# A hybrid decoder layer on eight cores: conditioning weights by column blocks, first-position products on VectorE, x loaded ahead of the weights

## The chip, the cores and the metric

The kernel runs on the 8 cores of one Trainium2 chip, as one program on every core. The metric is device time in microseconds of the slowest core. No core talks to another: each takes 2 of the 16 sequences. Within a core there are five engines with a queue of instructions each: TensorE (PE; PEld is its weight load), VectorE (DVE), ScalarE (ACT), GpSimd (POOL) and SyncE (SP). They are ordered by hand, with semaphores. SP and POOL also issue the transfers: SP's go into the hardware queue (q1 in the profile), POOL's into the software queue (q0), and both queues are carried by the same 16 DMA engines. A transfer that changes the type on the way (float32 in memory, bfloat16 in SBUF) is issued by POOL.

## What is computed

```python
mod = silu(c) @ w_ada + b_ada                   # c: 16 x 1024, w_ada: 1024 x 3072
shift, scale, gate = split(mod, 3)
h = rmsnorm(x, g_pre) * (1 + scale) + shift     # x: 16 x 2048 x 1024, float32
gu, gv, gg, rq, rk, rv, rg = split(h @ w_in, 7) # w_in: 1024 x 3584, groups of 512 columns
# gMLP: per chunk of 128 positions and group of 128 columns
y_gmlp = gu * (tril(w_s) @ layernorm(gv) + b_s) * silu(gg)
# retention, 4 heads of 128: rotary on rq and rk, decayed causal scores in the chunk,
# a state of 128 x 128 per head carried from chunk to chunk
o = (rotary(rq) @ rotary(rk).T * decay) @ rv + rotary(rq) @ state
y_ret = groupnorm(o) * silu(rg)
out = x + gate * rmsnorm(concat(y_gmlp, y_ret) @ w_out, g_post)
```

## The kernel before

A core has 32 chunks of 128 positions by 1024 (`G`), 16 for each of its two sequences. For a chunk, x is loaded (`front`), its squares are summed on ScalarE (`sq`), the root is taken on POOL (`rs`), x is scaled to bfloat16 (`xs`) and transposed; scale and shift are put on the transposed tile (`hT_half`, one half on ScalarE and one on VectorE, for the first seven chunks). Then come seven projections of 8 matmuls each (`project`), named by their column group: gv, v, q and k (`qk_`), gg, rg, u. Around them stand the rotation (`rot_cos` and `rot_sin` on VectorE, `rot` on POOL), the transpose of q and k, the scores, the state (`kv`), the output of a head (`o_`), the two norms, the mixing, and the output projection (`out`) four chunks later.

The program has three parts. The **head** handles chunks 0 to 2 (`N0` = 3) with an order written out by hand, since the weights are only arriving: conditioning first, then the projections group by group, for three chunks each, as the groups land. The **loop** runs from `s` = 3 and handles one chunk in each turn; its first matmuls are gv of chunk 3, `project(b_gv(s), s, O_GV, "pe_gv")`. The **tail** handles the last chunks. In the loop `x_transpose` and `qk_transpose` and `y_transpose` are transposing transfers on SP; in the head they are done on PE, except that of q and k of chunk 2, `qk_transpose(2)` on SP.

In the head of the kernel before:

- POOL first issues the eight loads of w_ada (`L295`), each 128 rows of `w_ada` by 2048 columns (shift and scale), into four buffers; from the fifth on each waits for the matmuls of the one four before it. All eight must be in before any column of shift or scale is complete.
- SP loads x of chunk 0, waits for three and five of these blocks before x of chunks 1 and 2, and after the sixth loads the q and k columns of `w_in` in eight row blocks of 512 KB (`wq0` to `wq7`), float32.
- PE multiplies those eight blocks with the first position's h of both sequences in float32 (`first_q0k0`, `L497`), since the first position's score is taken from float32 values. VectorE casts the blocks to bfloat16 (`L1071`).
- POOL waits for `wq4` and then issues the five other groups of `w_in` (`L288`; v, gv, rg, gg, u, two transfers each), the gate columns of w_ada (`L361`, two) and the upper half of `w_out` (`L364`, one). The lower half comes through SP in four blocks (`wo`), scaled by ScalarE (`L801`).
- In the queue of SP, x of chunks 3 to 7 follows right behind the q and k blocks. Later stand: wait for gg's weights, two `wo` blocks, `qk_transpose(2)`, two more `wo` blocks, x again for the residual.

The order of ScalarE in the loop matters below. A turn `s` begins with

```python
xs(s + 2)
sq(s + 3)      # needs x of chunk s + 3
...
vh_(s)         # rg of this turn on PE waits for it
```

## Time and profile before

| | |
|---|---|
| Time, median of 3 runs | 628.28 us (627.36 to 651.39) |
| The profiled execution's own time | 628.4 us |
| Its span on the slowest core (core 6) | 626.9 us (the cores: 623.9 to 626.9) |
| Busy share in the span | PE 91%, DVE 66%, ACT 58%, POOL 49% |
| Granted TensorE clock of core 6, mean | 0.988 |
| Read from HBM, written | 64.19 MB, 16.78 MB |

Shares of busy time are means over stages with different limits, and the change touches the head alone. So the numbers to read are those of the first 120 us: when a queue was full, what landed when, and where PE began the loop.

### The profile page before, as it was taken

To read this page: it belongs to the slowest core of one execution; us is meant where nothing else is said; L and a number is where in the kernel's file an instruction comes from. 1 tells how busy PE (TensorE), PEld (TensorE's weight loads), DVE (VectorE), ACT (ScalarE), POOL (GpSimd) and SP (SyncE) were. 2 spreads that over 40 slices of the span, in tenths; PEclk is the share of its full clock that TensorE was granted. 3 is DMA by queue.
4 is the path that set the end of the run, shared out by engine and by line. 5 is a ranking of instruction groups with operands and counts; after the bars stand their busy time and mean duration, and the time that the engine had idled before them with its cause. 6 is when DMAs were issued, how large, how long until landed. Compare 5 with 4: busy or idle time off the path is not lost.

```text
span 626.9 us, 12822 instructions; the slowest of 8 cores (623.9 to 626.9 us)
## 1 busy us (share of the span) xinstructions
PE 572.4 (91%) x3266; PEld 277.1 (44%) x3266; DVE 414.8 (66%) x1197; ACT 362.0 (58%) x830; POOL 307.1 (49%) x472
## 2 busy tenths in 40 slices
PE   0159878999999999999999999999999999999995
PEld 0122333554544444444444444444444444444442
DVE  2026461786679666977778666966696668777656
ACT  2133234664766566677677667676667667765343
POOL 1115355244566555555455555555555555544441
PEclk9999998999999999999999999999999999999998
DMA  7999999743655675565765555555665745444214
GB/s 135 191 302 242 195 174 189 217 102 55 130 149 140 152 152 144 143 149 122 153 151 143 128 135 135 142 143 137 152 151 152 150 139 118 118 118 102 67 20 168
DMA packets 111728, 90.99 MB, mean 145 GB/s; under 512 B 89768, under 2 KB 95272, under 8 KB 111656
## 3 DMA queue, kind: packets, MB, share of 16 engines
q1 hardware_dynamic: 103640, 77.58, 48.7%
q0 software_dynamic: 8016, 12.58, 13.4%
q8 instruction: 29, 0.48, 0.3%
q14 instruction: 43, 0.35, 0.2%
HBM read 64.19 MB, written 16.78 MB: 129 GB/s over the span
## 4 chain that ended last, share of the span: by engine, by line
PE 76%; DVE 7%; DMA 5%; POOL 5%; issue 4%; ACT 2%; DVEq 0%; POOLq 0%; ACTq 0%
PE pr L419 22%; PE pq L486 15%; PE pq L419 15%; PE p L419 15%; DMA stage<-w_ada 5%; PE pq L497 3%; PE p L473 1%; PE pr L444 1%; PE p L466 1%; PE p L464 1%; ACT vh L761 1%; PE p L451 1%; POOL lnr L309 1%; DVE Bt L974 1%; DVE At L970 1%
## 5 line engine op out<-in xcount | busy, mean ns | idle before, releaser
L419 PE MATMUL pr<-w_in_sb,hT 128*128 128x512 bf16 x760 | 176.1, 381 | 0.5 <-ACT vh L761 0.4
L419 PE MATMUL p<-w_in_sb,hT 128*128 128x512 bf16 x520 | 123.5, 381 | 0.0
L419 PE MATMUL pq<-w_in_sb,hT 128*128 128x512 bf16 x512 | 118.5, 385 | 0.0
L419 PEld LDWEIGHTS pr<-w_in_sb,hT 128*128 128x128 bf16 x760 | 73.9, 98 | 92.3 <-issue 10.2
L486 PE MATMUL pq<-w_out_sb,yT 128*128 128x512 bf16 x464 | 105.0, 379 | 0.0
L1032 DVE TENSOR_TENSOR tmpz<-pq,gp 128x512 f32<-128x512 f32 x58 | 39.9, 690 | 93.9 <-ACT junk L795 93.7
L740 ACT ACTIVATE hT<-hT,shT,gsT 128x128 bf16<-128x128 bf16 x200 | 79.7, 494 | 0.0
L761 ACT ACTIVATE vh<-pr,lnb,lnr 128x128 f32<-128x128 f32 x120 | 45.2, 457 | 53.0 <-POOL lnb L311 53.0
L419 PEld LDWEIGHTS pq<-w_in_sb,hT 128*128 128x128 bf16 x512 | 49.3, 99 | 54.5 <-issue 2.4
L795 ACT ACTIVATE junk<-pq 128x512 bf16<-128x512 f32 x58 | 34.7, 598 | 64.4 <-PE pq L486 64.2
L486 PEld LDWEIGHTS pq<-w_out_sb,yT 128*128 128x128 bf16 x464 | 45.3, 98 | 54.9 <-issue 1.1
L419 PEld LDWEIGHTS p<-w_in_sb,hT 128*128 128x128 bf16 x520 | 48.4, 98 | 47.5 <-issue 0.8
L317 POOL TENSOR_TENSOR vln<-vh,lngB 128x512 bf16<-128x512 f32 x32 | 40.8, 1273 | 57.6 <-ACT vh L761 56.0
L306 POOL TENSOR_TENSOR lnr<-lnmv,eps 128x4 f32<-128x4 f32 x32 | 6.4, 201 | 123.1 <-DVE lnmv L932 123.1
L770 ACT ACTIVATE onb<-p,gnb,gnr 128x128 bf16<-128x128 f32 x128 | 48.1, 459 | 16.9 <-POOL gnb L335 16.8
L729 ACT ACTIVATE xsb<-xf,rstd 128x1024 bf16<-128x1024 f32 x32 | 36.9, 1156 | 15.0 <-POOL rstd L301 15.0
L342 POOL TENSOR_TENSOR y<-onb,srg 128x512 bf16<-128x512 bf16 x32 | 37.3, 1165 | 13.6 <-ACT onb L770 10.3
L723 ACT ACTIVATE junk<-xf 128x1024 bf16<-128x1024 f32 x32 | 34.0, 1062 | 14.4 <-DMA xf<-x 14.4
L325 POOL TENSOR_TENSOR qk<-At,Bt 128x512 bf16<-128x512 f32 x31 | 39.4, 1269 | 4.7 <-DVE Bt L974 4.6
L346 POOL TENSOR_TENSOR zr<-zra,neghalf 128x1 f32<-128x1 f32 x32 | 17.7, 552 | 48.7 <-DVE zra L1014 48.7
L326 POOL TENSOR_TENSOR qk<-At,Bt 128x512 bf16<-128x512 f32 x31 | 40.5, 1306 | 0.0
L959 DVE SCALAR_TENSOR_TENSOR y<-p,cpk_sb,ug 128x128 bf16<-128x128 f32 x124 | 35.0, 344 | 8.2 <-DVE ug L952 7.3
(146 smaller groups left out, 804.1 us busy)
## 6 DMA issues: line engine op xcount, KB each, us to landing
xf<-x SPq DMA_DIRECT2D x32, 512.0 KB, 4.9
xb<-x SPq DMA_DIRECT2D x29, 512.0 KB, 3.3
out<-xb SPq DMA_DIRECT2D x29, 512.0 KB, 5.4
w_in_sb<-w_in POOLq DMA_DIRECT2D x10, 512.0 KB, 29.3
stage<-w_ada POOLq DMA_DIRECT2D x8, 512.0 KB, 13.2
stage<-w_ada POOLq DMA_DIRECT2D x2, 1024.0 KB, 53.7
xb<-w_in SPq DMA_DIRECT2D x3, 512.0 KB, 11.6
gp<-w_in SPq DMA_DIRECT2D x2, 512.0 KB, 15.8
```

The lines of the kernel that those rows point to most:

```text
L317: e.tensor_tensor(out=vln[c % 2][:], in0=vh[:], in1=lngB[:], op=ALU.mult).then_inc(s_["pool_ln"], 1)
L325: e.tensor_tensor(out=q4[:, :, 0, :], in0=A4[:, :, 0, :], in1=B4[:, :, 0, :], op=ALU.subtract)
L326: e.tensor_tensor(out=q4[:, :, 1, :], in0=A4[:, :, 1, :], in1=B4[:, :, 1, :], op=ALU.add).then_inc(s_["pool_rot"], 1)
L342: e.tensor_tensor(out=y[g % 2][:, 512:1024], in0=onb[:], in1=srg[g % 2][:], op=ALU.mult).then_inc(s_["pool_yr"], 1)
L419: ins = e.matmul(ps, lhsT=hT[c % 3][:, k, :], rhs=w_in[:, k, col0:col0 + 512], start=(k == 0), stop=(k == 7))
L486: ins = e.matmul(b_z(c)[:, half * 512:(half + 1) * 512], lhsT=yT[c % 3][:, k * 128:(k + 1) * 128], rhs=w_out[:, k, half * 512:(half + 1) * ...
L729: e.activation(out=xsb[c % 2][:], in_=xf[c % 3][:], func=AF.Copy, scale=rstd[:, c % NX:c % NX + 1]).then_inc(s_["act_xs"], 1)
L740: ins = e.activation(out=hT[c % 3][:, k, :], in_=src, func=AF.Identity, scale=gsT[:, k, b:b + 1], bias=shT[:, k, b:b + 1])
L761: ins = e.activation(out=vh[:, qs], in_=b_gv(c)[:, qs], func=AF.Identity, scale=lnr[c % 2][:, q:q + 1], bias=lnb[c % 2][:, q:q + 1])
L770: ins = e.activation(out=onb[:, hs], in_=p7[:, hs], func=AF.Identity, scale=gnr[g % 2][:, h:h + 1], bias=gnb[g % 2][:, h:h + 1])
L959: ins = e.scalar_tensor_tensor(out=y[c % 2][:, qs], in0=b_mix(c)[:, qs], scalar=bsT[:, q:q + 1], in1=ug[:, qs], op0=ALU.add, op1=ALU.mult)
L1032: e.tensor_tensor(out=zbuf(c)[:, hs], in0=b_z(c)[:, hs], in1=gp[c // NCH][:, hs], op=ALU.mult).then_inc(s_["dve_zt"], 1)
```

## The change

- **Layouts.** The host lays out the weights anew. `w_ada` becomes eight column blocks: block k holds shift columns and scale columns 128k to 128k+127 for all 1024 rows, 128 partitions by 2048. The gate columns become a tensor of 128 by 8192, the q and k columns of `w_in` one of their own, and the other five groups each 128 partitions by 4096, so that a transfer reads 8 KB in a row per partition instead of 2 KB, and for the gate 16 KB instead of 4 KB. In SBUF `w_in` goes by group, then by row block.
- **Conditioning by blocks.** After block k of w_ada, 16 matmuls give shift and scale of 128 columns (`ada`). VectorE finishes them (`shift_scale`), puts them on the already transposed tiles of chunks 0 to 2 (`modulate`), and PE adds row block k to the q and k projections of all three chunks (`first_qk`). ScalarE casts the q and k weights.
- **First position.** VectorE multiplies each float32 block of the q and k weights with the first position's h and accumulates, for both sequences (`first_product`, 128x1024 float32, in the space of `w_out`). At the end 16 float32 matmuls with a selector sum over the partitions (`first_q0k0`), and one more sums the heads (`pe_s4`).
- **Loads.** SP issues x of chunks 0 to 2 and the eight q and k blocks without a wait. POOL waits for x of chunk 1 before its first w_ada block. It issues the w_in groups after `wq5`, and the upper half of `w_out` after the first-position matmuls. SP then issues x of chunk 3 and the constants; `qk_transpose(2)`; after gg's weights have landed x of chunk 4; after u's weights x of chunk 5, the four `wo` blocks, x of chunk 6, the residual's x of chunk 0 and x of chunk 7.
- **Order.** `rot` of chunks 0 to 2 have buffers of their own. `sq(4)` stands ahead of `hT_half(3)` on ScalarE, and `rt(4)`, which waits for it, ahead of `hT_half(3)` on VectorE; all four `wo` scalings are in the turn s = 3 of the loop.

```diff
 # SP, head
             front(0)
-            e.wait_ge(s_["pe_ada"], 3)
             front(1)
-            e.wait_ge(s_["pe_ada"], 5)
             front(2)
-            e.wait_ge(s_["pe_ada"], 6)
             for k in range(8):
-                load(wq_stage[k], win_d[k * 128:(k + 1) * 128, O_RQ:O_RQ + 1024], f"wq{k}")
-            load(cmask[:], cmask_d[:, :], "c1")
+                load(wq_stage[k], wqk_d[k * 128:(k + 1) * 128, :], f"wq{k}")
+                if k == 1:
+                    load(cmask[:], cmask_d[:, :], "c3")
+            front(3)
             load(wsTf[:], wsT_d[:, :], "c1")
             load(lngB[:], lng_d[:, :], "c2")
-            front(3)
+            qk_transpose(2)
+            e.wait_ge(d_["w_gg"], 32)
             front(4)
+            e.wait_ge(d_["w_gu"], 32)
             front(5)
+            for k in range(4):
+                load(wo_stage[k][:], wout_d[(4 + k) * 128:(5 + k) * 128, :], f"wo{k}")
             front(6)
+            load(xb[0][:], x_d[0:128, :], "xb0")
             front(7)
...
 # POOL, head
+            e.wait_ge(d_["x1"], 16)
+            wada(0)
+            wada(1)
             e.wait_ge(s_["dve_r0"], 1)
...
+            rs(0)
+            wada(2)
+            rs(1)
+            rs(2)
+            wada(3)
...
+            wada(7)
+            e.wait_ge(d_["wq5"], 16)
+            wload(O_RV, "w_rv")
+            wload(O_GV, "w_gv")
+            wload(O_RG, "w_rg")
+            wload(O_GG, "w_gg")
+            rot(0)
+            rot(1)
+            rs(3)
+            wload(O_GU, "w_gu")
+            rot(2)
             e.wait_ge(s_["pe_ada"], 8)
             for kk in range(2):
...
+                e.dma_start(out=gate_stage[:, kk * 4096:(kk + 1) * 4096], in_=wgate_d[:, kk * 4096:(kk + 1) * 4096]).then_inc(d_["gate"], 16)
+            e.wait_ge(s_["pe_q0"], 1)
             e.dma_start(out=w_out[:, 0:4, :], in_=wout_d[0:512, :].rearrange("(k p) c -> p k c", p=128)).then_inc(d_["w_o"], 16)
...
 # PE, head
+            x_transpose(0)
+            x_transpose(1)
+            ada(0)
+            x_transpose(2)
+            ada(1)
             for k in range(8):
...
+                first_qk(k)
+                if k + 2 < 8:
+                    ada(k + 2)
+            first_q0k0()
...
-            e.wait_ge(s_["dve_hT"], 4)
+            e.wait_ge(s_["dve_hT"], 1)
             y_transpose(1)
...
 # ScalarE, head: its end
             gg(2)
-            wo(0)
+            sq(4)
             hT_half(3)
-            wo(1)
             yT_(0)
+            xs(4)
             yT_(1)
+            sq(5)
...
 # VectorE, head
+            def first_product(k):
+                e.wait_ge(d_[f"wq{k}"], 16)
+                e.wait_ge(s_["dve_lq"], k + 1)
+                for b in range(NB):
+                    if k == 0:
+                        e.tensor_scalar(out=acc[b], in0=wq_stage[k], scalar1=Lq[:, k, b:b + 1], scalar2=None, op0=ALU.mult)
+                    else:
+                        e.wait_ge(s_["dve_acc"], NB * k + b - 1)
+                        e.scalar_tensor_tensor(out=acc[b], in0=wq_stage[k], scalar=Lq[:, k, b:b + 1], in1=acc[b],
+                                               op0=ALU.mult, op1=ALU.add)
...
             for k in range(8):
+                modulate(k)
+                first_product(k)
+                if k < 7:
+                    shift_scale(k + 1)
...
             ug_yg(0)
             ug_yg(1)
+            rt(4)
             hT_half(3)
             ug_yg(2)
+            rt(5)
```

## Rows read from the trace of the kernel before

**Rows 1.** The page: its first line, and the DMA row of the 40 slices.
```profile
span 626.9 us, 12822 instructions; the slowest of 8 cores (623.9 to 626.9 us)
...
DMA  7999999743655675565765555555665745444214
```

**Rows 2.** Windows: stretch, length, busy time by engine, granted clock, DMA share, GB/s.
```profile
5.00:10.00 5.00, 0.00 (x0) 0.00 (x0) 2.41 (x8) 1.99 (x4) 0.00 (x0) 1.00 0.92 186
...
60.00:65.00 5.00, 5.00 (x25) 2.25 (x23) 3.26 (x6) 3.23 (x4) 2.26 (x3) 1.00 1.10 150
...
105.00:110.00 5.00, 3.70 (x15) 1.68 (x16) 1.82 (x5) 2.57 (x5) 1.71 (x2) 0.66 1.09 163
...
120.00:125.00 5.00, 5.00 (x31) 2.52 (x30) 3.79 (x13) 3.44 (x9) 2.20 (x5) 1.00 0.43 172
```

**Rows 3.** DMA view, w_ada alone, 16 to 22 us: packets, MB, share.
```profile
q0 software_dynamic: 277, 1.00, 103.0%
```

**Rows 4.** DMA view, q and k weights alone, 37 to 42 us.
```profile
q1 hardware_dynamic: 501, 1.81, 104.3%
```

**Rows 5.** DMA view, w_ada beside q and k weights, 31 to 35 us.
```profile
q0 software_dynamic: 126, 0.46, 68.0%
q1 hardware_dynamic: 120, 0.43, 35.9%
```

**Rows 6.** DMA view, gate weights beside the transpose, 100:104 and 109:111; a later transpose alone, 128:131.
```profile
q0 software_dynamic: 355, 0.70, 96.1%
q1 hardware_dynamic: 358, 0.09, 17.1%
...
q0 software_dynamic: 184, 0.37, 107.3%
...
q1 hardware_dynamic: 1056, 0.26, 62.8%
```

**Rows 7.** Line L214 (transposes of q and k), then L364 (upper half of w_out).
```profile
L214 SPq DMA_TRANSPOSE qkT<-qk x29: 1232/1233/2204, 92.0 to 582.4; - x29
...
DMA to landing us min/median/max: 3.0/3.1/19.5
...
L364 POOL DMA_DIRECT2D w_out_sb<-w_out x1: 802/802/802, 54.4 to 54.4; - x1
...
DMA to landing us min/median/max: 62.4/62.4/62.4
```

**Rows 8.** Timeline of SP: start, length, queue, line, operation.
```profile
86.12 0.34 SPq L198 DMA_DIRECT2D wo_stage<-w_out  x1
...
92.02 2.20 SPq L214 DMA_TRANSPOSE qkT<-qk  x1
```

**Rows 9.** Timeline of PE, head's end and the loop's first turn.
```profile
106.30 0.58 PE L473 MATMUL p<-vln,wsTb 128*128 128x128 bf16 x4 [2.32 <-ACT gp L783]
...
114.29 1.89 PE L419 MATMUL pr<-w_in_sb,hT 128*128 128x512 bf16 x8
...
122.53 3.62 PE L419 MATMUL pr<-w_in_sb,hT 128*128 128x512 bf16 x16
```

**Rows 10.** Timeline of ACT and DVE: durations of the steps behind a chunk's x.
```profile
110.62 1.51 ACT L740 ACTIVATE hT<-p,shT,gsT 128x128 bf16<-128x128 bf16 x4 [3.05 <-PE p L410]
...
116.51 1.04 ACT L723 ACTIVATE junk<-xf 128x1024 bf16<-128x1024 f32 x1
117.45 0.19 ACT L723 ACTIVATION_READ_ACCUMULATOR junk<-xf 128x1 f32 x1
...
112.23 1.10 DVE L922 TENSOR_SCALAR hT<-p,gsT,shT 128x128 bf16<-128x128 bf16 x4
```

**Rows 11.** Lines L1041, L288 and L511: count, then ns min/median/max.
```profile
L1041 DVE SCALAR_TENSOR_TENSOR xb<-tmpz,zr,xb x28: 1273/1275/1285, 152.7 to 609.3; 128x1024 f32<-128x1024 f32 x28
...
L288 POOL DMA_DIRECT2D w_in_sb<-w_in x10: 750/774/877, 45.2 to 52.1; - x10
...
L511 PE MATMUL p<-sqs,ones_f x2: 352/352/352, 22.2 to 22.4; 128*128 128x2 f32 x2
```

More of the change, by code:

```diff
@@ new lines, in first_qk, with first_q0k0 @@
+            def first_qk(k):
+                e.wait_ge(s_["dve_hm"], k + 1)
+                e.wait_ge(s_["act_cast"], k + 1)
+                for c in range(N0):
+                    for half in range(2):
+                        ins = e.matmul(b_qk(c)[:, half * 512:(half + 1) * 512], lhsT=hT[c][:, k, :], rhs=w_in[:, O_RQ + half, k, :],
+                                       start=(k == 0), stop=(k == 7))
+                    if k == 7:
+                        ins.then_inc(s_["pe_k"], 1)
+            def first_q0k0():
+                e.wait_ge(s_["dve_acc"], 16)
+                for b in range(NB):
+                    for j in range(8):
+                        ins = e.matmul(p7[:, 2 * j:2 * j + 2], lhsT=acc[b][:, j * 128:(j + 1) * 128], rhs=sel[:, b, :],
+                                       start=(b == 0 and j == 0), stop=(b == NB - 1 and j == 7))
@@ L807, in s_bf @@
                 e.activation(out=Sbf[:], in_=T[:], func=AF.Copy).then_inc(s_["act_sb"], 1)
-            table(0)
-            sq(0)
-            xs(0)
-            sq(1)
-            xs(1)
-            sq(2)
-            hT_half(0)
-            xs(2)
-            hT_half(1)
-            hT_half(2)
+            sq(0)
+            sq(1)
+            xs(0)
+            sq(2)
+            xs(1)
+            xs(2)
+            table(0)
+            for k in range(8):
+                e.wait_ge(d_[f"wq{k}"], 16)
+                e.activation(out=w_in[:, O_RQ:O_RK + 1, k, :], in_=wq_stage[k].rearrange("p (g c) -> p g c", g=2), func=AF.Copy).then_inc(s_["act_cast"], 1)
             sq(3)
-            sq(4)
             xs(3)
-            xs(4)
-            sq(5)
             qkT_(0)
@@ new lines, in modulate @@
+            def modulate(k):
+                if k == 0:
+                    e.wait_ge(s_["dve_raw"], N0)
+                for c in range(N0):
+                    ins = e.tensor_scalar(out=hT[c][:, k, :], in0=hT[c][:, k, :], scalar1=gsT[:, k, 0:1], scalar2=shT[:, k, 0:1],
+                                          op0=ALU.mult, op1=ALU.add)
+                ins.then_inc(s_["dve_hm"], 1)
+                if k > 0:
+                    e.wait_ge(s_["dve_lq"], k)
+                e.tensor_tensor(out=Lt[:], in0=x0n[:, k, :], in1=gsT[:, k, :], op=ALU.mult).then_inc(s_["dve_x0"], 1)
+                e.wait_ge(s_["dve_x0"], k + 2)
+                e.tensor_tensor(out=Lq[:, k, :], in0=Lt[:], in1=shT[:, k, :], op=ALU.add).then_inc(s_["dve_lq"], 1)
@@ L1084, in _ @@
-            rt(3)
-            rt(4)
+            raw(1)
+            shift_scale(0)
+            raw(2)
+            for k in range(8):
+                modulate(k)
+                first_product(k)
+                if k < 7:
+                    shift_scale(k + 1)
+                if k == 3:
+                    e.wait_ge(d_["c3"], 16)
+                    for h in range(4):
+                        ins = e.tensor_scalar(out=cmask4[:, h * 128:(h + 1) * 128], in0=cmask[:], scalar1=1.0 / gC[h], scalar2=None, op0=ALU.mult)
+                    ins.then_inc(s_["dve_ws"], 1)
@@ L1229 @@
     gkv, epsp, gCi, invf, cst = _consts()
+    wa = w_ada[:, :2 * D].reshape(8, 128, 2, 8, 128)
+    groups = w_in.reshape(8, 128, 7, 512)
     shared = dict(
-        w_ada=w_ada, w_in=w_in, w_out=w_out, wsT=f(ws.transpose(2, 0, 1).reshape(128, 512)),
+        w_ada=f(wa.transpose(3, 1, 0, 2, 4)).reshape(D, 2 * D),
+        w_gate=f(w_ada[:, 2 * D:].reshape(8, 128, D).transpose(1, 0, 2)).reshape(128, 8 * D),
+        w_qk=f(w_in[:, 1536:2560]),
+        w_in=f(groups[:, :, [0, 1, 2, 5, 6]].transpose(2, 1, 0, 3)).reshape(5 * 128, 4096), w_out=w_out, wsT=f(ws.transpose(2, 0, 1).reshape(128, 512)),
         lng_r=f(np.broadcast_to(lng.reshape(1, 512), (128, 512))), **cst)
```

278 lines of the change are left out of this document (127 added, 151 removed).

## The prediction

> **What bounds the kernel now.** I read the page first, then windows of 5 us over the head, the DMA view of single stretches, and the timelines of SP and PE. The page's DMA row [rows 1] shows the second to the seventh slice (15.7 us each, so up to 110 us) at 9 tenths, and only later slices lower. The windows [rows 2] sharpen that: at 5 to 10 us the DMA share is already 0.92, it is above 1 until 110, and falls to 0.43 at 120 to 125. So for about 112 us the 16 engines carry one unbroken stream of weights, and the head waits for it, at first directly (w_ada, then the q and k blocks), later through the chains around it. PE begins the loop at 114.3 [rows 9]. After 120 us PE is busy without a gap (5.00 of 5 us) and the change touches nothing there. The question is therefore only when the loop's first turns run, and what the stream has landed by then.
>
> **Prices of the stream.** w_ada alone moves 1.00 MB in 6 us, 167 GB/s as landed in bfloat16, in rows of 4 KB [rows 3]. The hardware queue alone moves 1.81 MB in 5 us, 362 GB/s [rows 4]. The w_in groups, rows of 1 KB as landed, move at 150 GB/s [rows 2]. The gate, rows of 2 KB, moves 0.37 MB in 2 us, 185 GB/s [rows 6]. Per 512 KB: w_ada 3.14 us, a block of q and k or of x 1.44 us. To test these I add up before: full from 7 us, w_ada 25.1, x of chunks 0 to 7 11.5, q and k 11.5, constants 1.7, four w_in groups 4.19 MB / 150 = 28.0; that puts gg's weights at 84.8. SP, which waits for them, goes on at 86.1 [rows 8]. The sum holds within 1.3 us.
>
> **The change, part by part.**
> *Conditioning by blocks, casts on ScalarE, products on VectorE.* Before, q and k projections can start only after w_ada, 16 float32 products and the casts, at 57 us. Now w_ada and the q and k blocks arrive together, 3.14 + 1.44 = 4.6 us for a pair. VectorE's work per pair is two products like L1041's 128x1024, 2 x 1.275 = 2.55 [rows 11], three modulations at a quarter of L922's 1.10 [rows 10], 0.82, and four operations on two columns, at most 0.275 each, 1.1: 4.5 us. So it keeps up, barely. The stream delivers the eighth pair at 7 + 4.3 (x) + 8 x 4.6 = 48, VectorE ends at 53, and q and k of three chunks are then complete. The 16 matmuls that sum over partitions are 32 passes; L511's two start about 0.2 apart [rows 11] and last 0.35, so 6 to 11 us. They and the rotations put v at about 57 to 60, where before it began at 68. This part gains about 10 us on PE, and costs nothing beside it.
> *Larger rows.* w_in: 5.24 MB at 167 instead of 150 saves 3.6 us. The gate's rows grow too, from 2 KB to 8 KB as landed; nearest row is again 167, so 2.10 MB cost 12.6 instead of 11.3, 1.3 lost. Both ends: no gain in w_in (0) and 185 for all that POOL loads.
> *The new order of loads.* gg's weights land at 7 + 4.3 + 25.1 + 11.5 + 3.1 (x of chunk 3, constants) + 25.1 = 76, u's at about 84. From there to the loop PE needs what it needs before from mix of chunk 0 to the loop, 114.3 - 106.3 = 8.0 [rows 9], and one projection ahead, 1.7: the loop *could* start at 94. That is the promise of this change, 20 us. I don't forecast it, for one reason.
> *The transpose in front of x.* `qk_transpose(2)` goes out on SP when o of chunk 1 is done, about 72 by the chain above. x of chunk 4, then 5, the four `wo`, and 6 stand behind it in the same queue. In [rows 6] the gate's 355 packets and the transpose's 358 went through in the same 4 us: one for one. In [rows 5] it is 126 to 120, also one for one, though the packets of the one queue take twice the time of the other's. A transpose has 1056 packets [rows 6]. Alone it lands in 3.1 us; the one of the head took 19.5 [rows 7]. Now the packets of POOL's queue are of 4 KB: a transpose packet takes 17.1% x 64 / 358 = 0.031 us of an engine, a w_ada-like one 103% x 96 us / 277 = 0.357 [rows 3]. A pair is 0.388 / 16 = 24 ns. u's and the gate's 768 packets take 18.6 us, and the last 288 with w_out's 2 KB packets, at 4 us / 358 each, 3.2. Issued at 72 with 3 us to the first packet, it lands at about 97, and x of chunk 4 some 3 us later, 100.
> The same from the other side, which I trust more: before, w_out lands at 54.4 + 62.4 = 116.8 [rows 7], and by then x of chunks 5 to 7 and three `wo` are in, 6 x 1.44 = 8.6, which are now behind x of chunk 4. So it is at 116.8 - 8.6 - 3.6 + 1.3 - 1.4 (half of what may be left of w_out, 0 to 2.8) = 104.5. I take **104.5** for x of chunk 4.
> *What waits for it.* `sq(4)` now stands ahead of `hT_half(3)` on ScalarE: 1.04 + 0.19, then 1.51, VectorE's half 1.10 [rows 10], `y_transpose(1)` on PE 0.6 and some 0.4 of handing over: 4.8. The loop begins at 109.3 instead of 114.3, **5.0 earlier**. PE has then stood idle from 94, and restarts at the lower clock, 1.2 GHz. Before, the stretch with such a restart (105 to 110) was granted 0.66 [rows 2], 5 x 0.34 = **1.7 lost**. The extra two `wo` scalings in the turn s = 3 (2.4 us of ScalarE) lie beside PE's seven projections of that turn, and vh of chunk 3 waits for `sq(6)`: x of chunk 6 is in at 104.5 + 8.6 = 113, vh done at 116 to 118, while PE asks for it at 109.3 + 10 = 119. It just fits.
> Sum: 628.4 - 5.0 + 1.7 = **625.1**. The profiled execution (628.4, span 626.9) and the median (628.28) are alike, so no shift: **625 us**.
>
> **A rule against the row.** One for one is what the rows show. The Trainium skill's "DMA: Bandwidth & Descriptors", section Queues, rings and completion order, says that an engine changes queue only after a whole packet, of typically 9 to 17 descriptors. If the 256-byte pieces of a transpose went 16 to a turn, it would be through in some 4 us even here; the trace (358 beside 355) speaks against that. What it would make of the time is rival B.
> The same skill's "SBUF — State Buffer", Bandwidth, warns that VectorE in a two-port mode keeps GpSimd from writing descriptors, so that a POOL load stands still. In [rows 11] the ten w_in issues, beside VectorE's casts, took 0.75 to 0.88 us each, no longer wait. It is rival E.
>
> **Rivals.** A is the forecast, 621 to 629 with the unknowns of the stream: chance 0.40.
> **B: the transpose is let through.** x of chunk 4 lands by 85, the loop opens at 94. Next late is x of chunk 6: behind x of 5 and four `wo`, beside gate and w_out; the whole stream up to it is 104.5 + 8.6 - 1.4 = 111.7. Then `sq` 1.2 and vh 1.5: rg of chunk 3 starts at 114.4 rather than 124.3 (halfway in the 16 matmuls of [rows 9]): 628.4 - 9.9 + 1.7 = 620. For it: 3.1 us alone. Against: [rows 5, 6]. 0.14.
> **C: the contiguous layout is read faster.** All that POOL loads (12.6 MB) at the gate's 185 instead of 167: 7.3 us less; 618 from A, 613 from B, and 606 if x of chunk 6 too gets ahead. Against: rows that grew from 2 KB to 4 KB (185 to 167) didn't get faster. 0.20, of which 0.14 under 615.7.
> **D: slower than before.** Its place is the same queue. If w_in's longer rows gain nothing (+3.6) and w_out is all carried before x of chunk 4 (+1.4), which happens when the gate goes in 8 KB packets (256 fewer for the transpose to pair with), x lands at 109.5 and the loop at 114.3, with the cold restart: 630; with vh then late behind x of chunk 6, up to 636. It decides from x of chunk 4 at 107.8 on, 3.3 us behind the forecast. For it: the gain is only 3 us. 0.19.
> **E: POOL's queue runs dry.** If the descriptors can't be written while VectorE multiplies, busy 4.5 of each 4.6 us from 18 to 53, the groups of w_in start some 15 us late: 640 and more. It would need issues of over 4 us where [rows 11] have 0.9. 0.07, half of it over 2%.
>
> **The numbers.** About 2%, 12.6 us, is what a measurement of this kernel tells from no change. Faster by more (under 615.7): C's 0.14 and 0.02 of B. Slower by more (over 640.9): E's half and 0.03 of D: 0.06. In all 0.16 faster, 0.06 slower, 0.78 within. The range holds A, B and nearly all of D, and C's upper part: 612 to 635, leaving out C's lower (0.09), E (0.07) and the ends of D (0.04).
>
> **What would show it.** Right: the transpose of chunk 2 takes over 20 us to land; x of chunk 4 lands within 3 us of 104.5; PE idle 10 to 15 us just before the loop, waiting behind `sq(4)`; gg's weights at 76, w_in at over 160 GB/s; first gv of the loop near 109. Wrong: a transpose of under 10 us (B); POOL's queue alone at over 180 GB/s (C); the DMA share under 0.9 anywhere between 10 and 100 us (E); or PE reaching gg only after 90, which would put VectorE's products, not the stream, on the path.

## The result and the profile after

The kernel after takes 626.70 us, the kernel before 628.24 us (medians of 16 runs each); the ratio is 0.9979, with a 95% interval of 0.9972 to 0.9986. That is 1.3 us faster, clear of no change and well under 2%. The forecast was 625 us, 3.3 us faster; the time lies in its range.

The profiled execution's slowest core is core 0. Everything about it that follows is from that core. The page's first line and its DMA row, and then windows over the head (columns as in [rows 2]):

```profile
span 625.1 us, 12867 instructions; the slowest of 8 cores (621.9 to 625.1 us)
...
DMA  7999999643555776565655555565656654444204
```
```profile
60.00:65.00 5.00, 4.78 (x24) 2.83 (x25) 4.90 (x8) 0.00 (x0) 4.72 (x4) 0.66 1.02 172
95.00:100.00 5.00, 0.05 (x1) 0.00 (x0) 0.00 (x0) 0.00 (x0) 0.00 (x0) 0.91 1.07 148
100.00:105.00 5.00, 0.00 (x0) 0.00 (x0) 0.00 (x0) 0.00 (x0) 0.00 (x0) 0.50 1.10 157
105.00:110.00 5.00, 0.00 (x0) 0.00 (x0) 1.09 (x5) 3.58 (x8) 0.55 (x1) 0.50 1.06 374
110.00:115.00 5.00, 4.48 (x19) 2.31 (x20) 2.04 (x7) 3.17 (x5) 0.55 (x1) 0.50 1.00 329
115.00:120.00 5.00, 4.95 (x33) 2.84 (x33) 4.24 (x20) 2.43 (x4) 1.56 (x4) 0.89 0.83 276
120.00:125.00 5.00, 5.00 (x31) 2.53 (x30) 3.46 (x10) 3.69 (x10) 2.38 (x3) 1.00 0.06 23
```

The stream of weights is as dense as before and ends some 5 us earlier (share 0.06 at 120 to 125, where [rows 2] has 0.43). But from 95 to 105 no compute engine does anything, and the DMA engines are at 1.07 and 1.10 all the while. The timelines of PE, SP and ScalarE say what they wait for:

```profile
94.21 0.61 PE L495 MATMUL p<-identb,y 128*128 128x128 bf16 x8
110.52 1.01 PE L495 MATMUL p<-identb,y 128*128 128x128 bf16 x8 [15.48 <-DVE hT L952]
111.33 3.62 PE L434 MATMUL pr<-w_in_sb,hT 128*128 128x512 bf16 x8
...
129.16 1.67 PE L434 MATMUL pr<-w_in_sb,hT 128*128 128x512 bf16 x7
```
```profile
79.75 1.50 SPq L222 DMA_TRANSPOSE qkT<-yT  x1
81.42 5.35 SPq L206 DMA_DIRECT2D xf<-x  x2
```
```profile
106.42 1.06 ACT L749 ACTIVATE junk<-xf 128x1024 bf16<-128x1024 f32 x1 [15.82 <-DMA xf<-x]
107.38 0.19 ACT L749 ACTIVATION_READ_ACCUMULATOR junk<-xf 128x1 f32 x1
107.47 1.49 ACT L764 ACTIVATE hT<-p,shT,gsT 128x128 bf16<-128x128 bf16 x4
```

The mix of chunk 2, PE's last work ahead of the loop, starts at 94.7 (112.7 in the kernel before, on its core 6), 18.0 us earlier. Then PE waits 15.5 us for hT of chunk 3, which stands on ScalarE behind `sq(4)`, which waits 15.8 us for x of chunk 4, issued at 81.4. Ahead of that in SP's queue is the transpose of chunk 2, issued at 79.75. Its line, and the queues in 84 to 88, 92 to 96 and 96 to 100 us (columns as in [rows 3]):

```profile
L222 SPq DMA_TRANSPOSE qkT<-yT x1: 1502/1502/1502, 79.8 to 79.8; - x1
...
DMA to landing us min/median/max: 3.0/3.1/25.1
```
```profile
q0 software_dynamic: 89, 0.70, 99.2%
q1 hardware_dynamic: 75, 0.02, 3.6%
...
q0 software_dynamic: 118, 0.58, 92.1%
q1 hardware_dynamic: 120, 0.03, 5.5%
...
q0 software_dynamic: 271, 0.55, 93.9%
q1 hardware_dynamic: 271, 0.07, 16.6%
```

89 to 75, 118 to 120, 271 to 271: one packet for one, as in [rows 5, 6], with packets of POOL's queue that last 6 to 23 times as long as a transpose's (share by packets). So the transpose lands after 25.1 us, at 104.9, and x of chunk 4 at 106.4. The restart is cold: the first gv of the loop runs at 111.3 with a granted clock of 0.50 (1.2 GHz) until 115. gv of chunk 4 follows at 129.2, where the kernel before had it at 129.5. The mix of chunk 4 is at 147.0 instead of 147.8, the mix of the last chunk at 596.0 instead of 596.9. Over all eight cores the mix of chunk 3 is at 122.1 to 125.4, before at 123.0 to 126.0: nearly nothing of the 18 us is left there.

### The profile page after: what moved, and what is told of

The parts are those of the page before. It is cut to its first block, busy times and chain, and to the rows that moved or that the text cites. A ratio compares the mean times of both kernels' runs of the same rounds, so it can differ in the third digit from the quotient of the medians.

```text
span 625.1 us, 12867 instructions; the slowest of 8 cores (621.9 to 625.1 us)
## 1 busy us (share of the span) xinstructions
PE 562.2 (90%) x3207; PEld 279.4 (45%) x3268; DVE 434.1 (69%) x1251; ACT 365.1 (58%) x826; POOL 304.0 (49%) x472
## 4 chain that ended last, share of the span: by engine, by line
PE 73%; DMA 10%; DVE 7%; issue 5%; POOL 2%; ACT 2%; DVEq 1%; SPq 0%; POOLq 0%; ACTq 0%
PE pr L434 22%; PE pq L501 15%; PE p L434 15%; PE pq L434 15%; DMA xf<-x 5%; DMA stage<-w_ada 4%; PE pr L459 1%; PE p L479 1%; PE p L481 1%; PE p L488 1%; PE p L466 1%; DVE w_out_sb L1113 1%; PE p L533 1%; DVE lnst L958 1%; POOL gnr L336 1%
## 5 line engine op out<-in xcount | busy, mean ns | idle before, releaser
L434 PE MATMUL pr<-w_in_sb,hT 128*128 128x512 bf16 x715 | 169.9, 384 | 1.7 <-ACT vh L785 0.4
L434 PE MATMUL p<-w_in_sb,hT 128*128 128x512 bf16 x489 | 116.2, 380 | 0.8
L434 PE MATMUL pq<-w_in_sb,hT 128*128 128x512 bf16 x491 | 112.7, 379 | 0.7
L434 PEld LDWEIGHTS pr<-w_in_sb,hT 128*128 128x128 bf16 x736 | 72.3, 99 | 88.8 <-issue 9.3
L501 PE MATMUL pq<-w_out_sb,yT 128*128 128x512 bf16 x456 | 104.6, 379 | 0.4
L434 PEld LDWEIGHTS p<-w_in_sb,hT 128*128 128x128 bf16 x504 | 46.9, 98 | 45.2 <-issue 0.3
L328 POOL TENSOR_TENSOR qk<-At,Bt 128x512 bf16<-128x512 f32 x29 | 36.8, 1271 | 21.4 <-DVE Bt L1004 21.4
L329 POOL TENSOR_TENSOR qk<-At,Bt 128x512 bf16<-128x512 f32 x29 | 37.8, 1305 | 0.0
```

The lines of the kernel that those rows point to most:

```text
L328: e.tensor_tensor(out=q4[:, :, 0, :], in0=A4[:, :, 0, :], in1=B4[:, :, 0, :], op=ALU.subtract)
L329: e.tensor_tensor(out=q4[:, :, 1, :], in0=A4[:, :, 1, :], in1=B4[:, :, 1, :], op=ALU.add).then_inc(s_["pool_rot"], 1)
L434: ins = e.matmul(ps, lhsT=hT[c % 3][:, k, :], rhs=w_in[:, group, k, :], start=(k == 0), stop=(k == 7))
L501: ins = e.matmul(b_z(c)[:, half * 512:(half + 1) * 512], lhsT=yT[c % 3][:, k * 128:(k + 1) * 128], rhs=w_out[:, k, half * 512:(half + 1) * ...
```

## The experiments

All ratios are to the kernel before, with runs of it on the same chip. "Mix of chunk 3" is the start of its four matmuls on the slowest core, some 12 us of unstalled work behind the loop's first gv: 125.4 in the kernel after and 126.0 in the one before.

**1. x of chunks 4 and 5, then also 6, ahead of the transpose** (`x45_ahead`, `x456_ahead`).

```diff
+            front(4)
+            front(5)
+            front(6)        # x456_ahead only
             qk_transpose(2)
             e.wait_ge(d_["w_gg"], 32)
-            front(4)
             e.wait_ge(d_["w_gu"], 32)
-            front(5)
```


> x of chunks 4 and 5 is issued ahead of the transpose of q and k of chunk 2, else as the changed kernel (626.7 us, ratio to before 0.998). Theory Q (the transpose, one packet for one of POOL's, holds x of chunk 4, and sq(4) holds the loop): gv of chunk 3 moves from 111.3 to about 97, but scores of chunk 2 then wait for the transpose itself (104 to 106 instead of 114.7), and vh of chunk 3 still waits for x of chunk 6, which the same stream lands near 116; so the idle stretch is cut in two and only 2 to 4 us are gained: ratio 0.992 to 0.995. Rival B (the bytes of the stream alone set the loop's start, order does not matter): gv of chunk 3 stays at 109 to 113, ratio 0.997 to 0.999. Rival V (VectorE's products and PE's chain set it): no change, 0.998.

0.9948 (0.9934 to 0.9961). The loop opened at 98.7, and then waited for the transpose itself:

```profile
107.72 0.59 PE L459 MATMUL pr<-qkT 128*128 128x128 bf16 x4 [7.14 <-DMA qkT<-yT]
```


> x of chunks 4, 5 and 6 is issued ahead of the transpose of chunk 2. Theory Q: as with 4 and 5, and vh of chunk 3 is free too; only the scores of chunk 2 wait for the transpose, until about 106 to 108 (the weights are 4 us later); the loop's rest runs 7 to 9 us earlier than in the changed kernel: ratio 0.984 to 0.989. Rival B: 0.997 to 0.999. If Q holds but the transpose isn't what ends last, the ratio is under 0.98.

0.9945 (0.9930 to 0.9961), less than expected. A third block in front delayed u's weights (u of chunk 0 waited 4.4 us), the transpose, now 31.4 us long, was waited for 5.7 us, and the loop opened at 104.6. So x of chunk 4 was the first of two waits that end within a few microseconds of each other.

**2. The cold restart** (`warm_clock`).

```diff
             mix(2)
+            e.wait_ge(s_["act_on"], 2)
+            for _ in range(66):
+                e.matmul(p7, lhsT=identb[:], rhs=w_in[:, O_GV, 0, :], start=True, stop=True)
             e.wait_ge(s_["dve_hT"], 1)
```


> 66 extra matmuls of 512 columns, whose result nothing uses, fill the 15 us in which PE idles before the loop; nothing else differs from the changed kernel. The loop's first turns in the changed kernel ran at 0.50 of the clock from 110 to 115 and 0.89 from 115 to 120, which is 3.0 us lost. Theory C (the restart costs what the clock rows say): 2.5 to 3 us gained, ratio 0.993 to 0.994. Rival: the loop's first turn is bound by ScalarE and x of chunk 6, not by PE, so the clock costs nothing net: ratio 0.997 to 0.998.

0.9967 (0.9955 to 0.9979), against 0.9979. The clock was 1.00 through the opening. The two intervals overlap, so no gain is shown; 0.0012 are 0.8 us. The trace of the slowest core (core 1) shows why so little came out:

```profile
108.73 1.10 DVE L955 TENSOR_SCALAR hT<-p,gsT,shT 128x128 bf16<-128x128 bf16 x4 [1.24 <-ACT hT L767]
113.90 0.61 PE L495 MATMUL p<-identb,y 128*128 128x128 bf16 x8
```

hT of chunk 3 is ready at 109.8, but the 66 extra matmuls, put in front of it in PE's queue, run until 113.9, and the first gv starts at 114.3. So the filling held the opening back by some 4 us; on five of the eight cores the loop begins when it ends and not when hT comes. Behind the opening the warm clock shows: from the first gv to the mix of chunk 3 it is 11.7 us, as in the kernel before, where the kernel after needs 14.1 on its slowest core. The cold restart costs 2.4 us there.

**3. VectorE's products** (`half_products`). From block 2 on, the products of sequence 1 cover 8 columns instead of 1024, so part of the first-position values is left out.

```diff
+                        n = 8 if b == 1 else D
-                        e.scalar_tensor_tensor(out=acc[b], in0=wq_stage[k], ...
+                        e.scalar_tensor_tensor(out=acc[b][:, 0:n], in0=wq_stage[k][:, 0:n], ...
```


> The products of the first position for sequence 1 run over 8 columns instead of 1024 from the second block on (the first score of sequence 1 is left out), which takes 7 x 1.2 = 8 us from VectorE. Theory Q: this work ends 15 us before it is needed, PE is idle later in any case: u of chunk 2 ends at most 2 us earlier, the loop starts at 111, ratio 0.997 to 0.999. Rival V (the products are on the path): the loop starts 3 to 8 us earlier, ratio 0.985 to 0.993.

0.9977 (0.9968 to 0.9987). PE waited 15.6 us in the same place. The products are off the path.

**4. The law of the queues** (`gate_small`): eight gate loads of 2 KB packets.

```diff
-            for kk in range(2):
-                e.dma_start(out=gate_stage[:, kk * 4096:(kk + 1) * 4096], ...
+            for kk in range(8):
+                e.dma_start(out=gate_stage[:, kk * 1024:(kk + 1) * 1024], ...
```


> The gate weights in eight loads whose packets are 2 KB as landed instead of 8 KB; everything else as in the kernel after. Theory (one packet of the transpose for one packet of the other queue, whatever its size): after u's weights, at 88 us, the transpose pairs with four times as many, four times shorter gate packets, as in [rows 6] some 355 pairs in 4 us; its last 950 packets need about 11 us, so it lands at 98 to 101 instead of 104.9, x of chunk 4 at 100 to 103, PE's idle time before the loop falls from 15.5 to 10-12 us and the loop's first gv is at 106 to 108; ratio to the kernel before 0.993 to 0.996. Rival (the transpose gets a share of time or of bytes, not a packet for a packet): it still lands at 103 to 106, ratio 0.998.

0.9963 (0.9951 to 0.9975). The queues from 88 to 92 us, and PE's wait:

```profile
q0 software_dynamic: 319, 0.58, 93.2%
q1 hardware_dynamic: 308, 0.08, 14.3%
```
```profile
110.03 1.01 PE L495 MATMUL p<-identb,y 128*128 128x128 bf16 x8 [11.73 <-DVE hT L952]
```

319 to 308 in these 4 us, where the kernel after had 97 to 95. A share of time or bytes would have left that unchanged, so one packet for one is shown. The transpose took 20.0 us to land on this core. That can't be held against the 25.1 above, since it was issued 3.3 us later (83.0): core 6 of the kernel after issued it at 83.0 too and took 21.0. Over all eight cores it landed at 99.3 to 103.0, where the kernel after has 102.7 to 104.9. With the late issue, x of chunk 4 (105.9) and the first gv (110.8) came later on the slowest core than I had expected.

**5. POOL's queue empty when the transpose is issued** (`gate_late`): the gate and w_out loads stand behind `ln(2)`, at about 92 us.

```diff
             ln(2)
+            # the gate's two loads and w_out's, moved here from behind rot(2)
             rs(4)
```


> POOL issues the gate's and w_out's upper loads only after the last ln of the head, at about 92 us instead of 74 to 80, so that the transpose of chunk 2 meets only the rest of u's weights. Theory (the transpose waits only for the packets of POOL's queue, and x of chunk 4 only for the transpose): the transpose lands by 88 to 90, x of chunk 4 by 92, PE's idle time before the loop falls to 0-4 us and the loop's first gv is at 96 to 99. Next late is then what was moved: the gate weights and w_out (landing after 110 and 120), or x of chunk 6 behind the wo blocks. If nothing is late there, ratio 0.975 to 0.98; if half is given back in the turns s = 3 to 5, 0.985 to 0.99. Rival (x of chunk 4 is late for another reason, such as SP's wait for gg's weights): x of chunk 4 still after 100, ratio 0.998.

0.9945 (0.9932 to 0.9958). The two transposes of the early loop, chunk 2's and chunk 3's:

```profile
L222 SPq DMA_TRANSPOSE qkT<-yT x1: 1593/1593/1593, 84.0 to 84.0; - x1
...
DMA to landing us min/median/max: 3.2/3.2/3.2
...
L222 SPq DMA_TRANSPOSE qkT<-qk x1: 1792/1792/1792, 117.7 to 117.7; - x1
...
DMA to landing us min/median/max: 9.8/9.8/9.8
```

With nothing in POOL's queue the same transpose takes 3.2 us instead of 25.1. The loop opened at 100.4 and the mix of chunk 3 came at 114.1, 11.3 us earlier. And yet the mix of chunk 4 was at 145.0, 2 us earlier: PE waited 1.8 us for the gate's weights, chunk 3's transpose met w_out, which had been moved, and stood behind blocks of x in its own queue (from 118 to 122 us 263 packets of q0 and 73 of q1), PE waited 4.4 us for it, and from 120 to 130 ran at a granted clock of 0.50.

**6. No transposing transfer for chunk 2** (`pe_transpose`, `both_late`). q and k of chunk 2 go through PE and ScalarE, with the loads of POOL as in the kernel after, and late; `both_late` also has x of chunk 6 ahead of the `wo` blocks.

```diff
+            e.wait_ge(s_["dve_yg"], 2)
+            qk_transpose(2)            # PE
             e.wait_ge(s_["dve_hT"], 1)
...
             gg(2)
+            qkT_(2)                    # ScalarE
             sq(4)
...
-            qk_transpose(2)            # SP
```


> q and k of chunk 2 transposed on PE and copied by ScalarE, like chunks 0 and 1, so that no transposing transfer stands in SP's queue ahead of x of chunk 4; gate and w_out loads as in the kernel after. Theory (only the transpose delays x of chunk 4): x of chunk 4 lands at 80 to 84, the loop opens at 95 to 97; x of chunk 6, behind x of 5 and the four wo blocks and beside the gate, lands at 95 to 105 and sq(6) and vh of chunk 3 are not late, or late by up to 5 us; ratio 0.978 to 0.988. Rival (what the head gains is given back in the loop's first turns, whoever opens it): loop opens at 96, but gv of chunk 4 after 124; ratio 0.993 to 0.996, no better than with x of chunks 4 and 5 issued ahead.

> Both together (no transposing transfer in the head, gate and w_out loads from 92 us on), and x of chunk 6 ahead of the wo blocks. Theory: x of chunks 4 to 6 and the wo blocks are in by 96, the loop opens at 95 to 97 without PE standing idle for over 2 us, gate in at 107, w_out at 112, before their users: gv of chunk 4 at 111 to 114 instead of 129.2, ratio 0.973 to 0.980. Rival (given back later: the turns of the loop are paced by ScalarE or by transposing transfers, not by PE): loop opens at 96, gv of chunk 4 at 112, and yet gv of chunk 6 is less than 8 us earlier than in the kernel after; ratio 0.985 to 0.993.

0.9940 (0.9927 to 0.9953) and 0.9906 (0.9892 to 0.9921). PE's wait at the opening fell to 5.2 us in both. It is 5.17 or 5.18 on all eight cores of both runs, whenever the transfers land, so it is the order of ScalarE: I had put `qkT_(2)` ahead of `sq(4)` and `hT_half(3)`. In `both_late` the mix of chunk 3 was at 115.6, 9.8 us early, that of chunk 4 at 142.6, 4.4 early, again behind a wait for chunk 3's transpose, 3.6 us.

**7. The order on ScalarE and VectorE** (`order_only`, `order_full`). Loads and transposes as in the kernel after.

```diff
             gg(2)                      # ScalarE
-            sq(4)
             hT_half(3)
+            sq(4)                      # order_full: behind yT_(1), xs(4) behind it
...
-            rt(4)                      # VectorE
             hT_half(3)
+            rt(4)                      # order_full: behind ug_yg(2)
             ug_yg(2)
```


> The kernel after with one change: sq(4) and rt(4) stand behind hT_half(3) on ScalarE and VectorE, so that x of chunk 4 is off the path that opens the loop; loads and transposes as in the kernel after. Theory (x of chunk 4 is only the first of two waits at the same place, the other being the transpose of chunk 2 itself): the first gv of the loop at 96 to 100 instead of 111.3, but the scores behind it wait until the transpose lands at 103 to 108; with vh of chunk 3 then waiting for x of chunks 4 and 6, ratio to the kernel before 0.994 to 0.997. Rival (the transpose's own landing costs nothing once x of chunk 4 is off the path): ratio 0.985 or less.

0.9951 (0.9936 to 0.9967). The opening then waited for `ug_yg(2)`, behind `rt(4)`:

```profile
108.03 3.57 PE L434 MATMUL pr<-w_in_sb,hT 128*128 128x512 bf16 x8 [8.57 <-DVE ug L982]
```


> The kernel after with the order of ScalarE and VectorE changed: hT_half(3), both copies of y and ug_yg(2) stand ahead of everything that waits for x of chunk 4 (sq(4), rt(4), xs(4)). In order_only rt(4) still stood ahead of ug_yg(2), and the loop waited 8.6 us for it. Theory (behind x of chunk 4 stands a second wait of nearly the same length, the landing of the transpose itself): first gv of the loop at 94 to 99, then PE waits for the transpose until 103 to 108, and vh of chunk 3 for x of chunk 6 until after 118; gv of chunk 4 at 125 to 129, ratio 0.993 to 0.997. Rival (the ordering alone was the flaw of the change): gv of chunk 4 before 120, ratio 0.985 or less.

0.9960 (0.9946 to 0.9975). gv of chunk 3 at 99.2, and behind it two waits, for the transpose and for the mask, which stands on VectorE behind `rt(4)` and `rt(5)`:

```profile
104.74 0.38 PE L459 MATMUL pr<-qkT 128*128 128x128 bf16 x4 [3.63 <-DMA qkT<-yT]
...
113.16 0.26 PE L479 MATMUL p<-vp,msT 128*128 128x128 bf16 x1 [4.41 <-DVE msT L1018]
```

The order alone repairs as little as the transfer alone.

**8. Both, and chunk 3 through PE too** (`combo_early`, `combo_late`: `pe_transpose`'s edit for chunks 2 and 3, `hT_half(3)` ahead of `sq(4)`, x of chunk 6 ahead of the `wo` blocks; the POOL loads early and late).

```diff
                     ins.then_inc(s_["pe_gate"], 1)     # PE, end of the turn s = 3
+                    e.wait_ge(s_["act_gg"], N0 + 1)
+                    qk_transpose(N0)
...
                     wo(2)                              # ScalarE, end of the turn s = 3
                     wo(3)
+                    qkT_(N0)
```


> q and k of chunks 2 and 3 transposed on PE (no transposing transfer before the turn s = 4), x of chunk 4 off the path that opens the loop (order as in order_only), x of chunk 6 ahead of the wo blocks, gate and w_out loads early as in the kernel after. Theory (what the head gains was given back at transposing transfers that meet POOL's packets, and at the half clock behind each such wait): loop opens at 96 to 100, no wait of over 2 us for a transpose before 135, gv of chunk 4 at 115 to 119 unless x of chunk 6 (landing 108 to 114 beside the gate's packets) makes vh of chunk 3 late by 3 to 6 us; ratio 0.980 to 0.988. Rival (given back in the loop whatever the transposes do): ratio 0.990 or more, like both_late.

> As combo_early, with the gate and w_out loads issued from 92 us on. Theory: x of chunk 6 is in by 97 and vh of chunk 3 not late; gate in at 110 to 117, its matmuls at 114 to 117 wait up to 2 us; w_out in at 120 to 125, ahead of the output projection of chunk 0; no transposing transfer to slow down. gv of chunk 4 at 114 to 118; ratio 0.978 to 0.986. Rival (the turns s = 3 and 4 are held by other engines, so that both_late's 27 us between the mixes of chunks 3 and 4 stay): ratio 0.988 to 0.992.

0.9903 (0.9882 to 0.9924) and 0.9903 (0.9887 to 0.9919): the rival's number in both. The mixes of chunks 3 and 4 still lay 27 us apart, now since I had put the copy `qkT_(3)` behind two `wo` scalings on ScalarE:

```profile
124.18 0.59 PE L460 MATMUL pr<-qkT 128*128 128x128 bf16 x4 [3.16 <-ACT qkT L776]
```

**9. Wait after wait taken away** (`clean_head`, `clean_head_dma3`, `clean_loop`). The two runs above also waited 2.7 us for `ug_yg(2)` at the opening. `clean_head` puts `rt(4)` behind `ug_yg(2)`, `sq(4)` behind the copies of y, and the copy `qkT_(3)` ahead of the two `wo` scalings. `clean_head_dma3` leaves chunk 3 to the transposing transfer. `clean_loop` is that with `rt(4)` and `rt(5)` behind `mask(2)`, and `sq(5)` ahead of `xs(4)` on ScalarE.

```diff
-            rt(4)                      # VectorE; clean_head
             hT_half(3)
             ug_yg(2)
+            rt(4)
             rt(5)
...
                 mask(g)                # clean_loop: there instead
+                if s == N0:
+                    rt(4)
+                    rt(5)
```


> combo_early with its two remaining waits taken away: rt(4) behind ug_yg(2) and sq(4) behind the copies of y (2.7 us before the loop), and the copy of chunk 3's transposed q and k ahead of the last two wo scalings on ScalarE (3.2 us, and half clock behind it). Theory (every wait in the turns s = 3 and 4 costs its length and as much again in clock): no idle time of over 1.5 us on PE between 85 and 140, granted clock over 0.9 from 100 on, 27 us between the mixes of chunks 3 and 4 become 21 to 23; ratio 0.975 to 0.983. Rival (something paces the turn s = 4 beside these waits): the mixes stay 26 us or more apart, ratio 0.988 or more.

> As clean_head, but q and k of chunk 3 transposed by the transposing transfer on SP as in the kernel after; only chunk 2 goes through PE. Theory (a transposing transfer is slow only while POOL's queue carries packets): it is issued at 112 to 116, POOL's queue ends at 116 to 120, so it takes 4 to 8 us and PE waits up to 3 us for it; ratio 0.002 to 0.006 above clean_head's. Rival (it is as good as PE's): within 0.001 of clean_head.

> clean_head_dma3 with its last large wait taken away: rt(4) and rt(5) of VectorE, which wait for x of chunks 4 and 5, stand behind mask(2) instead of ahead of it, and sq(5) ahead of xs(4) on ScalarE. In clean_head_dma3 o of chunk 2 waited 3.3 us for that mask. Theory (each wait at the opening costs its length and some clock): the wait is under 0.7 us, 17.3 us between the mixes of chunks 2 and 3 become 14 to 15 on a warm core, ratio 0.980 to 0.984. Rival (vh of chunk 3, behind sq(4), sq(5), xs(4), xs(5) and sq(6), takes the wait's place): PE waits 2 to 4 us for vh, ratio 0.985 to 0.988.

0.9878 (0.9865 to 0.9892), 0.9863 (0.9849 to 0.9877) and 0.9868 (0.9848 to 0.9887). Behind an opening that late, PE is no better for chunk 3 than the transfer, against my expectation: there the transfer is issued at 119.0, with both queues nearly empty, and takes 3.1 us. `clean_head` and `clean_head_dma3` both wait 3.3 us for the mask. `clean_loop` takes that wait away, has the mix of chunk 3 at 110.7 instead of 117.2, and gains nothing:

```profile
114.28 1.89 PE L434 MATMUL pr<-w_in_sb,hT 128*128 128x512 bf16 x8
120.32 0.59 PE L459 MATMUL pr<-qkT 128*128 128x128 bf16 x4 [4.15 <-DMA qkT<-qk]
120.70 0.63 PE L466 MATMUL p<-vp,qk 128*128 128x128 bf16 x4
121.13 3.62 PE L434 MATMUL p<-w_in_sb,hT 128*128 128x512 bf16 x8
```

The transpose is issued at 113.3 now and takes 6.9 us. The queues on this core from 110 to 114 and from 114 to 118 us:

```profile
q1 hardware_dynamic: 336, 1.22, 87.0%
q0 software_dynamic: 66, 0.11, 15.8%
...
q1 hardware_dynamic: 652, 1.21, 123.7%
```

From 114 on POOL's queue has no packet left, so this transpose doesn't meet w_out. It stands behind blocks of x in its own queue: two, issued from 104.1 on, took 13.8 us to land (median), and 1.21 MB still go through q1 from 114 to 118. PE waits 4.2 us for it and then runs the projection at half clock (3.62 us for 8 matmuls, where 1.89 stands above it). 27.5 us between the mixes instead of 22.0.

**10. The last one** (`clean_loop_pe3`): `clean_loop` with chunk 3 through PE, its copy ahead of `on(2)`.


> clean_loop with q and k of chunk 3 too transposed on PE, their copy on ScalarE ahead of on(2). clean_loop brought the mix of chunk 3 to 111 us, 6.5 us before clean_head_dma3's 117, and had the same time: chunk 3's transposing transfer then waited 3.6 to 4.2 us and the mixes of chunks 3 and 4 lay 26 to 27 us apart. Theory (an opening earlier than the end of POOL's packets at 117 to 120 only helps if nothing that is waited for goes through a transposing transfer until then): no wait of over 1.5 us at 115 to 125, mixes 21 to 23 us apart, mix of chunk 4 at 132 to 134, ratio 0.976 to 0.981. Rival (another stream-bound step, the wo scalings or the gate rows, takes its place): mixes 25 us or more apart, ratio 0.985 or more.

0.9783 (0.9764 to 0.9803), 614.6 us: by the ratios 13.6 us faster than the kernel before and 12.3 faster than the one after. On core 1, the slowest, PE has no wait of over 1.5 us between 85 and 170 us; windows of that core:

```profile
110.00:115.00 5.00, 5.00 (x89) 3.40 (x87) 4.58 (x10) 3.16 (x5) 4.67 (x7) 1.00 1.02 325
115.00:120.00 5.00, 5.00 (x40) 2.73 (x38) 4.30 (x12) 4.54 (x8) 1.65 (x3) 1.00 0.56 193
120.00:125.00 5.00, 5.00 (x29) 2.45 (x27) 4.62 (x24) 4.27 (x10) 1.56 (x4) 1.00 0.90 171
```

PE is busy without a gap at a clock of 1.00 in these 15 us, the mixes of chunks 3 and 4 are at 111.2 and 133.3, 22.1 us apart. The same edit (chunk 3 through PE) gave nothing where the mix of chunk 3 was at 117 (`clean_head_dma3` to `clean_head`), and gives 5 us where it is at 111. The edit of the orders, too, gave nothing with the transposing transfer (`clean_head_dma3` to `clean_loop`), and gives 6 us without it (`clean_head` to this run): each needs the other.

**11. Clock in the conditioning** (`clean_loop_warm`): six extra matmuls of 128x512 behind each block of the conditioning.

```diff
                     ada(k + 2)
+                for _ in range(6):
+                    e.matmul(p7, lhsT=identb[:], rhs=w_in[:, O_RQ, k, :], start=True, stop=True)
```


> clean_loop with 48 extra matmuls of 128x512, six behind each block of the conditioning, whose results nothing reads, to keep PE at work while it waits for w_ada. Theory (since w_ada comes by blocks PE works in short pieces from 20 to 56 us, and its clock is then low from 60 to 70 us, where the kernel before had 1.00 on all cores): all cores are granted over 0.9 from 60 to 70, the 32 first-position matmuls take 3.8 us on each core instead of 3.7 to 6.4, v of chunk 0 starts at 61 to 62 on all, and the slowest core gains 2 to 4 us: ratio 0.003 to 0.006 below clean_loop's. Rival (the head is bound by the stream of weights, an earlier v or a faster clock is absorbed before u): within 0.0015 of clean_loop, or slower where the extra matmuls delay the next block.

0.9864 (0.9844 to 0.9884), the same as `clean_loop`. The granted clock from 60 to 65 was 0.73 to 1.00 by core, in `clean_loop` 0.50 to 0.69, and the 32 matmuls took 3.6 us on the slowest core instead of 4.8; but they began 2.3 us later (60.9), and the wait for chunk 3's transpose was 4.15 us in both. This bears on `clean_loop`, where any gain of the head was given back at chunk 3's transpose; what it would give in `clean_loop_pe3` was not tried.

## Why the prediction was right in its mechanism and wrong in its size

- *The conditioning by blocks feeds PE as the stream comes.* Right. The blocks came every 4.5 us, VectorE kept up, v began at 61.6 (57 to 60 forecast), and gg's weights were in at about 78.6 (76 forecast). The 32 matmuls of the first position took 3.8 us on this core, not 6 to 11; on core 2 of the same run, at a granted 0.50, they took 7.0.
- *The loop could start at 94.* Right on this core: the mix of chunk 2 starts at 94.7. On the others it starts at 95.6 to 99.9.
- *o of chunk 1 at 72, so the transpose issued there.* Wrong by 7 us: 79.1. PE works through its queue from 58 on and waits for `on(1)` for the last 1.3 us only. It moved the first of the two estimates of the landing (97), not the one that I took.
- *One packet for one; over 20 us to land.* Right: 25.1 us, and experiments 4 and 5 show the law from both sides. That the first estimate has 25 us too (72 to 97) is in part luck: it counted the gate in packets of 4 KB, 256 more than there were, and 3 us to the first packet, where none went through from 80 to 84.
- *x of chunk 4 at 104.5.* This is the step that failed, a term of the sum that was mis-sized: 106.4, 1.9 us later. The estimate left room for w_out's last part to come behind it. All of w_out went ahead: the gate in 8 KB packets gave the transpose fewer partners, as rival D had said, and w_out moved 0.55 MB from 96 to 100 us, 137 GB/s as landed, below the gate's 185 in [rows 6].
- *The cold restart, 1.7 us.* Mis-sized too. The clock rows give 2.5 us at 110 to 115 and 0.55 at 115 to 120, 3.0; the way from the first gv to the mix of chunk 3 grew from 11.7 to 14.1, 2.4. In the stretch of before from which I took it, PE was idle for 1.3 us [rows 2]; here it had been for 15. With x of chunk 4 late the first gv is at 111.3 instead of 109.3, 3.0 us ahead of before and not 5.0; with the restart the mix of chunk 3 is 0.6 us ahead, where the sum had 3.3. The last mix is 0.9 ahead and the span 1.8 shorter; where the other 0.9 us behind the last mix come from isn't shown.
- *Queued behind sq(4) and rt(4).* I named hT_half(3) only. `ug_yg(2)`, the copies of y and the mask stand behind the same x, and the transpose's own landing at the same place; experiments 1 and 7 show the transpose, `ug_yg(2)` and the mask each holding PE once x of chunk 4 is off its path. That made no difference to the forecast, but the "20 us promise" was behind four waits, not one.
- *VectorE's larger products and E's dry queue.* Not seen: the page's DMA row shows 9 up to the seventh slice, as in [rows 1]. The Trainium skill's "SBUF — State Buffer", SBUF: two separate sides, warns of descriptor writing held up while VectorE runs in a two-port mode. Nothing of it shows here: the w_in issues take 0.54 to 0.60 us each, less than in [rows 11].
- *B.* A transpose let through needs an empty POOL queue: 3.2 us there. The Trainium skill's "DMA: Bandwidth & Descriptors", Queues, rings and completion order, has an engine change queue after a packet of 9 to 17 descriptors; in these rows the queues alternate by single packets of the profile, 256 bytes on the side of the transpose.
- *C.* w_in came at 165 GB/s as landed (0.66 MB from 60 to 64 us; 150 before, 167 forecast) and the gate at 168 to 175, not at 185. The longer rows gained about what was forecast.
- *Not in the prediction at all:* the low clock at 60 to 70 us. The kernel before had 1.00 on all cores there; after it is 0.50 to 1.00 by core (0.50 to 0.73 from 60 to 65 on all), behind 35 us of matmuls in short pieces with waits for w_ada between them. On this core the 15 us wait covers it. Over the cores the mix of chunk 2 goes with it: 94.7 where the clock was 1.00 from 65 to 70 us, 98.7 and 99.9 on the two cores where it was 0.50.

Why 18 us at the head gave 1.3: behind the opening several waits end within a few microseconds of each other, and most hang on the same stream of transfers, which lasts until about 118 to 124 us in these runs. The first is x of chunk 4 behind the transpose of chunk 2, held one for one by POOL's packets. In the kernel after, these end at about 104. Behind it, SP's queue has its own backlog of x and `wo` blocks, and an earlier opening meets that (`clean_loop`) or, where POOL's loads were moved back, their packets as well (`gate_late`, `both_late`). Three more waits were orders of my own on ScalarE and VectorE (`ug_yg(2)`, the mask, the copy of q and k). Taking away one wait gave up to 2.5 us beyond the kernel after, whichever it was; taking away all of them gave 12.3. That chunk 3's transposing transfer was the last of them is shown by `clean_loop` against `clean_loop_pe3`, which differ in its path alone. It didn't wait for POOL's packets there, as I had written before that run, but for its own queue. Open is why the granted clock from 60 to 70 us differs between the cores of one run. Cores lie up to 5 us apart at the mix of chunk 2 (94.7 to 99.9 in the kernel after), in step with it, and that bears on which is slowest.

## What to carry over

When a transfer is late because two queues alternate packet for packet, count packets and not bytes: keep transposing transfers out of every stretch in which the other queue carries large ones, or do them on PE. The same holds for a transpose behind a backlog of plain blocks in its own queue (6.9 us instead of 3.1 in `clean_loop`). Before moving work earlier, list all that waits for the same transfer on every engine in order; a gain shows only when the last of them is gone. And price a wait of a few microseconds on PE above its length where the clock falls behind it: on the slowest cores 3.2 us cost 5.0 (`combo_early`) and 4.2 cost 5.4 (`clean_loop`), against the 22.1 us between the mixes of `clean_loop_pe3`. On core 0 of `combo_early`, where the clock stayed at 1.00, the same 3.2 us cost 2.2. When PE is kept at work through a wait, make sure that the filling ends before the wait does (`warm_clock`).

## What the runs showed of the hardware

- A transposing transfer of 1056 packets took 3.1 us alone, 3.2 with POOL's queue empty, 6.9 behind blocks of x in its own queue, with POOL's empty but for its first microsecond (`clean_loop`), 9.8 behind such blocks and beside w_out's 2 KB packets (`gate_late`). In the head it took 18.8 to 20.1 beside the gate's packets of 2 KB (`gate_small`, all cores), 19.5 to 25.1 with the gate in 8 KB packets (the kernel after, all cores), and 31.4 with three more blocks of x in front of it (`x456_ahead`).
- On the slowest cores a wait of 3.2 to 4.4 us at 115 to 128 us was followed by a window at a granted 0.50 (1.2 GHz) each time (`combo_early`, `both_late`, `gate_late`, `clean_loop`). It isn't so on every core: core 0 of `combo_early` waited 3.2 us and was granted 1.00 from 120 to 130.
- The clock was low at 60 to 65 us (0.50 to 0.69 on all cores of `clean_loop`) even where PE was busy for 5.00 of 5 us there. Ahead of that it had worked in short pieces between waits for w_ada, and with extra matmuls in these waits it was granted 0.73 to 1.00 (`clean_loop_warm`).
